# A backbone step on one core: weight loads behind two row gathers, three row buffers, projection and second norm by column halves

### Which function is being tuned?

```python
D_MODEL, N_EXPERTS, N_EXPERT_GROUPS, TOP_K, D_EXPERT = 1024, 16, 4, 2, 256

def _layer(x, mod, s0, grid_w, lp):
    sh1, sc1, gt1, sh2, sc2, gt2 = jnp.split(mod, 6, axis=-1)
    h = _rmsnorm(x, lp['norm1_g']) * (1 + sc1) + sh1
    mix, s_new = _token_mixers(h, s0, grid_w, lp)      # ends: concatenate([ya, yb, yc]) @ lp['w_out']
    x = x + gt1 * mix
    h = _rmsnorm(x, lp['norm2_g']) * (1 + sc2) + sh2
    x = x + gt2 * _moe(h, lp)
    return x, s_new

def _moe(h, lp):
    probs = jax.nn.softmax(ht @ lp['w_router'])
    # the two best experts of the best of four groups, gates = their shares
    def block(args):
        gu = jnp.einsum('td,edf->tef', hb, lp['moe_w_gu'])
        g_, u_ = jnp.split(gu, 2, axis=-1)
        act = jax.nn.silu(g_) * u_ * gb[..., None]
        return jnp.einsum('tef,efd->td', act, lp['moe_w_down'])
    ...
# at the end: y = _rmsnorm(x, final_g)
```

### Which lines change?

Four things are changed together. SyncE waits, after the gate and up weights of the first pair and the down weights of its first lane, until the rows of rounds 0 and 1 have landed, before it asks for any more weights. The gathers rotate through three buffers (the third is the residual's last tile, whose store GpSimd waits for), and GpSimd issues each one round earlier. The output projection signals each half of 512 columns; product, residual sum, square and norm go by halves, and the scaling by the modulation comes before the row factor. The first half of the last tile's projection weights' rows (`mix_first`) stands apart in `ORDER`, the transposed rows have two buffers, and the last steps are in another order. A semaphore is also folded into another one.

```diff
-                 ("mix", 4), ("router", 2), ("turn_h2", 3), ("h2", 4), ("router", 3), ("turn_h2", 4), ("router", 4)]
+                 ("mix_first", 4), ("turn_h2", 3), ("mix", 4), ("router", 2), ("router", 3), ("h2", 4), ("turn_h2", 4), ("router", 4)]
...
-        hrow = h2
+        hrow = [h2[:, 0, :], h2[:, 1, :], x1[:, NT - 1, :]]
...
-        h2T = take(D).rearrange("p (k q) -> p k q", k=KD)
+        h2T = [x.rearrange("p (k q) -> p k q", k=KD) for x in (take(D), rkvT[:, 2, :, :].rearrange("p k t -> p (k t)")[:, 0:D])]
...
                 for l in lanes:
+                    if i == 0 and l == 1:
+                        for r in range(2):
+                            sp.wait_ge(*at(f"rows_landed{r}", r))
                     sp.dma_start(wdn[buffer_of(i, l)].unsqueeze(1), ...
...
             def fetch_rows(i):
-                s = i % 2
-                if i >= 2:
-                    pool.wait_ge(*at("pe_did", ("turn_h", i - 2)))
+                s = i % 3
+                if i >= 3:
+                    pool.wait_ge(*at("pe_did", ("turn_h", i - 3)))
...
             def fetches(first, end, call):
-                for i in (first, first + 1):
+                for i in range(first, first + 3):
+                    if i == 2:
+                        pool.wait_ge(*at("sum_started"))
                     if i < end:
                         call(i, fetch_rows)
                 for i in range(first, end):
-                    if i + 2 < end:
-                        call(i + 2, fetch_rows)
+                    if i + 3 < end:
+                        call(i + 3, fetch_rows)
...
 # ScalarE
                 elif k == "mix":
-                    act.wait_ge(*at("dve_did", ("mix", t)))
...
-                    a.activation(h2[:, t % 2, :], x1[:, t, :], ACT.Square, accum_out=sumsq[:, 0, t:t + 1]).then_inc(...)
-                    a.activation(rstd[:, 0, t:t + 1], sumsq[:, 0, t:t + 1], ACT.Abs_reciprocal_sqrt, bias=eps[:, 0:1],
+                    for hf in range(2):
+                        act.wait_ge(*at("dve_did", ("mix", t, hf)))
...
+                        a.activation(squares, x1[:, t, hf * 512:(hf + 1) * 512], ACT.Square, accum_out=sumsq[:, 2 * hf, t:t + 1]) \
...
+                        if hf == 0:
+                            a.activation(rstd[:, 2, t:t + 1], sumsq[:, 0, t:t + 1], ACT.Identity, bias=eps[:, 0:1], scale=1.0 / D) \
...
+                    a.activation(rstd[:, 0, t:t + 1], sumsq[:, 2, t:t + 1], ACT.Abs_reciprocal_sqrt, bias=rstd[:, 2, t:t + 1],
...
 # VectorE
+            def scale_half(t, hf):
+                cs = slice(hf * 512, hf * 512 + 512)
+                after(("mix", t, hf))
...
+                v.tensor_tensor(h2[:, t % 2, cs], x1[:, t, cs], mods[:, SCALE2 - 1, min(t, 1), cs], ALU.mult) \
...
                     for hf in range(2):
-                        dve.wait_ge(*at("pe_did", ("mix", t)))
+                        dve.wait_ge(*at("pe_did", ("mix", t) if hf else ("mix_half", t)))
...
-                    v.tensor_tensor(x1[:, t, :], x1[:, t, :], mixed, ALU.add).then_inc(*did(("mix", t)))
+                        v.tensor_tensor(x1[:, t, cs], x1[:, t, cs], mixed[:, cs], ALU.add).then_inc(*did(("mix", t, hf)))
+                        if t:
+                            scale_half(t, hf)
...
-                    v.scalar_tensor_tensor(h2[:, t % 2, :], x1[:, t, :], rstd[:, 0, t:t + 1], mods[:, SCALE2 - 1, gi, :],
-                                           ALU.mult, ALU.mult).then_inc(*did(("h2_scaled", t)))
-                    after(("h2_scaled", t))
-                    v.tensor_tensor(h2[:, t % 2, :], h2[:, t % 2, :], mods[:, SHIFT2 - 1, gi, :], ALU.add).then_inc(*did(("h2", t)))
+                    for hf in range(2):
+                        cs = slice(hf * 512, hf * 512 + 512)
+                        after(("h2_scaled", t, hf))
+                        v.scalar_tensor_tensor(h2[:, t % 2, cs], h2[:, t % 2, cs], rstd[:, 0, t:t + 1], mods[:, SHIFT2 - 1, gi, cs],
+                                               ALU.mult, ALU.add).then_inc(*did(("h2", t) if hf else ("h2_half", t)))
...
 # TensorE
-                if part:
-                    x.then_inc(*did(("mix", t)))
+                    if part:
+                        x.then_inc(*did(("mix", t) if hf else ("mix_half", t)))
...
+                elif k == "mix_first":
+                    mix_part(t, 0)
                 elif k == "mix":
-                    if t:
+                    if t and t not in MIXED_ALONE:
                         mix_part(t, 0)
                     mix_part(t, 1)
                 elif k == "turn_h2":
-                    pe.wait_ge(*at("dve_did", ("h2", t)))
+                    pe.wait_ge(*at("dve_did", ("h2_half", t)))
...
                     for c in range(KD):
+                        if c == KD // 2:
+                            x.then_inc(*did(("turn_h2_half", t)))
+                            pe.wait_ge(*at("dve_did", ("h2", t)))
...
                         x = T_.transpose(ps[(1, 4)[c // 4]][:, ...], h2[:, t % 2, c * P:(c + 1) * P], ident[:, :])
...
                 elif k == "router":
                     pe.wait_ge(*at("act_did", ("h2", t)))
-                    pe.wait_ge(*at("dve_did", ("h2_T", t)))
...
                     for c in range(KD):
+                        if c == KD // 2:
+                            pe.wait_ge(*at("dve_did", ("h2_T", t)))
```

More of the change, by code:

```diff
@@ L263, in ada_mm @@
                 pe.wait_ge(*at("ada_b_landed"))
-                pe.wait_ge(*at("row_select", 1))
+                pe.wait_ge(*at("same", ("rows", 1)))
             nc.tensor.matmul(out, rowsel, adab[:, j, :], start=True, stop=False, skip_group_check=True)
@@ L1322, in build @@
         catA = take(2 * 4 * P).rearrange("p (s k q) -> p s k q", s=2, k=4)
-        h2T = take(D).rearrange("p (k q) -> p k q", k=KD)
+        h2T = [x.rearrange("p (k q) -> p k q", k=KD) for x in (take(D), rkvT[:, 2, :, :].rearrange("p k t -> p (k t)")[:, 0:D])]
         mixed = take(D)
+        squares = take(512)
         take = region(loraT[:, 0:2, :].rearrange("p a t -> p (a t)"))
@@ L1374, in build @@
                  ("head", 4), ("turn_h2", 1), ("h2", 2), ("mix", 3), ("router", 1), ("turn_a", 4), ("turn_h2", 2), ("h2", 3),
-                 ("mix", 4), ("router", 2), ("turn_h2", 3), ("h2", 4), ("router", 3), ("turn_h2", 4), ("router", 4)]
+                 ("mix_first", 4), ("turn_h2", 3), ("mix", 4), ("router", 2), ("router", 3), ("h2", 4), ("turn_h2", 4), ("router", 4)]
+        MIXED_ALONE = [t for k, t in ORDER if k == "mix_first"]
         def spare_rows(sp):
@@ L1388, in early_loads @@
             sp.dma_start(wout[:, 5:7, :], w[:, 1:3, :]).then_inc(*up16("w_out_rest"))
-        GATHERS = [f"{n}_landed{b}" for n in ("gu", "down") for b in range(2)] + ["rows_landed0", "rows_landed1", "row_added"]
+        GATHERS = [f"{n}_landed{b}" for n in ("gu", "down") for b in range(2)] + ["rows_landed0", "rows_landed1", "rows_landed2", "row_added"]
         def buffer_of(i, l):
@@ L1550, in fetch_rows @@
             def fetch_rows(i):
-                s = i % 2
-                if i >= 2:
-                    pool.wait_ge(*at("pe_did", ("turn_h", i - 2)))
-                g.indirect_dma_start(hrow[:, s, :], None, h_dram,
+                s = i % 3
+                if i >= 3:
+                    pool.wait_ge(*at("pe_did", ("turn_h", i - 3)))
+                g.indirect_dma_start(hrow[s], None, h_dram,
                                      bass.IndirectOffsetOnAxis(ap=token_u[:, i:i + 1], axis=0)).then_inc(*up16(f"rows_landed{s}", i))
@@ L1579, in fetches @@
                             pool.wait_ge(*at("spare_filled"))
-                            pool.wait_ge(*at("sum_started"))
                         call(i - 1, add_rows)
@@ L1594, in post_act @@
                 elif k == "mix":
-                    act.wait_ge(*at("dve_did", ("mix", t)))
[L1596 to L1601, removed]
-                    a.activation(rstd[:, 0, t:t + 1], sumsq[:, 0, t:t + 1], ACT.Abs_reciprocal_sqrt, bias=eps[:, 0:1],
+                    for hf in range(2):
+                        act.wait_ge(*at("dve_did", ("mix", t, hf)))
+                        if t or hf:
+                            act.wait_ge(*at("act_did", ("square", t, hf - 1) if hf else ("square", t - 1, 1)))
+                        a.activation(squares, x1[:, t, hf * 512:(hf + 1) * 512], ACT.Square, accum_out=sumsq[:, 2 * hf, t:t + 1]) \
+                            .then_inc(*up("act_did", ("square", t, hf)))
+                        act.wait_ge(*at("act_did", ("square", t, hf)))
+                        if hf == 0:
+                            a.activation(rstd[:, 2, t:t + 1], sumsq[:, 0, t:t + 1], ACT.Identity, bias=eps[:, 0:1], scale=1.0 / D) \
+                                .then_inc(*up("act_did", ("half_mean", t)))
+                    act.wait_ge(*at("act_did", ("half_mean", t)))
```

(72 more changed lines are left out.)

### What does the profiler show before the change?

The page is one execution under the profiler, slowest core; times in us unless marked ns, Lnnn a source line. Parts: engine busy times, 40 slices in busy tenths (PEclk is TensorE's granted clock), DMA queues, the critical chain, the costliest instruction groups (busy, mean ns, idle before and its releaser), DMA issues. The chain is left out here.

```text
span 888.2 us, 18486 instructions
## 1 busy us (share of the span) xinstructions
PE 747.3 (84%) x7710; PEld 453.2 (51%) x7710; DVE 477.1 (54%) x1051; ACT 262.4 (30%) x555; POOL 50.8 (6%) x89
## 2 busy tenths in 40 slices
PE   1889999999999759969898897999724999998960
PEld 1544555656555547757677784455521433333320
DVE  0221079965269878997989765353361233322332
ACT  1241113234463375655653630021100000000003
POOL 4000000000000000000000001000001121121110
PEclk9999999899999778978999999999755999998995
DMA  9892054134221001000000038512259599999857
GB/s 342 314 280 99 1 190 152 38 116 170 96 96 64 25 2 30 3 6 3 6 6 9 3 130 316 188 51 94 72 204 424 211 302 346 345 339 338 259 146 261
DMA packets 41036, 134.88 MB, mean 152 GB/s; under 512 B 6239, under 2 KB 8806, under 8 KB 36582
## 3 DMA queue, kind: packets, MB, share of 16 engines
q1 hardware_dynamic: 36676, 118.89, 36.3%
q0 software_dynamic: 4032, 14.68, 6.6%
q10 hardware_dynamic: 242, 0.08, 0.0%
HBM read 116.83 MB, written 17.33 MB: 151 GB/s over the span
## 5 line engine op out<-in xcount | busy, mean ns | idle before, releaser
L695 PE MATMUL banks<-arena 128*128 128x512 f32 x304 | 156.7, 597 | 0.0
L2026 PE MATMUL banks<-arena 128*64 128x512 f32 x448 | 100.9, 603 | 1.4 <-ACT arena L1616 0.8
L694 PEld LDWEIGHTS banks<-arena 128*128 128x128 f32 x304 | 56.9, 192 | 69.4 <-issue 69.2
L2026 PEld LDWEIGHTS banks<-arena 128*64 128x64 f32 x448 | 33.9, 139 | 65.2 <-issue 63.3
L694 PE MATMUL banks<-arena 128*128 128x128 f32 x304 | 60.6, 281 | 0.0
L1892 DVE TENSOR_TENSOR arena<-arena,banks 128x256 f32<-128x256 f32 x14 | 5.9, 421 | 87.7 <-ACT arena L1622 87.7
L552 DVE SCALAR_TENSOR_TENSOR arena<-arena 128x640 f32<-128x640 f32 x60 | 48.6, 873 | 0.0
L1622 ACT ACTIVATE arena<-banks 128x256 f32<-128x256 f32 x14 | 5.4, 384 | 140.1 <-PE banks L2026 140.1
L695 PEld LDWEIGHTS banks<-arena 128*128 128x128 f32 x304 | 46.6, 194 | 0.0
L2363 PE MATMUL banks<-arena 128*128 128x512 f32 x80 | 35.5, 597 | 7.8 <-ACT arena L211 6.2
L981 DVE TENSOR_TENSOR arena<-arena 128x30 f32<-128x30 f32 (+14 forms) x120 | 39.8, 332 | 4.1
(11 more groups left out here) (368 smaller groups left out, 1398.8 us busy)
## 6 DMA issues: line engine op xcount, KB each, us to landing
arena<-in_moe_w_gu_dram SPq DMA_DIRECT2D x16, 2048.0 KB, 13.7
arena<-in_ada_w_dram SPq DMA_DIRECT2D x11, 2048.0 KB, 8.9
arena<-in_w_in_dram SPq DMA_DIRECT2D x5, 2048.0 KB, 10.1
arena<-in_moe_w_down_dram SPq DMA_DIRECT2D x8, 1024.0 KB, 12.4
arena<-modulations SPq DMA_DIRECT2D x8, 512.0 KB, 7.7
catBC<-in_moe_w_down_dram SPq DMA_DIRECT2D x4, 1024.0 KB, 5.7
rkvT<-in_moe_w_down_dram SPq DMA_DIRECT2D x4, 1024.0 KB, 9.2
sum_rows<-arena SPq DMA_DIRECT2D x5, 512.0 KB, 2.6
```

The lines of the kernel that those rows point to most:

```text
L694: T_.matmul(ctx_[:, 0:P], w, h1T[:, k, 0:P], start=(k == 0), stop=(k == KD - 1))
L695: x = T_.matmul(lat[:, :], w, h1T[:, k, P:T], start=(k == 0), stop=(k == KD - 1))
L2026: x = T_.matmul(ps[2 + s][rows, :], hT[:, s, c, rows], wgu[buffer_of(i, l)][:, c, :], start=(c == 0), stop=(c == KD - 1))
```

### What were the times without the change?

| | us |
|---|---|
| time, median of three runs | 892.31 |
| the profiled execution, its own time | 890.01 |
| its span in the trace | 888.2 |
| TensorE (PE) busy in the span | 747.3 |
| VectorE (DVE) busy | 477.1 |
| ScalarE (ACT) busy | 262.4 |

### What happened to the run time?

The kernel now needs 2.2% less time.

After the change the kernel takes 872.05 us (median of four runs, 871.35 to 873.19) against 891.71 us before (four runs). The ratio is 0.9781, with a 95% interval of 0.9764 to 0.9798: 19.7 us less. The profiled execution took 872.2 us with a span of 870.4 us; before it was 890.01 and 888.2, so the two traces have to account for 17.8 us.

What follows compares the result with a forecast made beforehand. TensorE was taken to bound the output projection, a chain of small steps the routing, TensorE with the weight stream behind it the expert rounds. Gains of 5 + 6 + 6 = 17 us gave 875 us, between 869 and 882.

Steps and rivals of the forecast that it cites:

- The chain behind the projection: Last tile, projection to router: working by column halves ends the router near 636.5 us; 5 us gained, 4 if clock falls.
- The first gather: First expert round: with 5 MB of weights ahead instead of 12, rows arrive near 672 us, not 678.26; 6 us gained.
- The later rounds: Later expert rounds: a third buffer issues gathers about 12 us earlier; 6.3 us, plus 2 clock, less 2 weights; 6 gained.
- The way to a slower kernel: Gathers still land at 678, held-back 7 MB end near 697 or later, later loads slip: 895 us; chance of slower 0.03.

Runs made afterwards that it cites:

- the kernel with the wait after 6 MB: The changed kernel with SyncE's wait one load later, so 6 MB instead of 5 are asked for ahead of the first gathers: 874.56 us, ratio 0.9799.

### Why the prediction held in sum, and where its terms missed

The forecast was 875 us, from three terms of 5, 6 and 6 us. Measured are 872.05 us: 19.7 us less by the medians, 17.8 by the two traces. The main cause is that TensorE waits less for gathered rows: its first rows come 7.3 us sooner behind the last router, and in the later rounds, where it no longer waits for any, 6.7 us went; beside these stands a shorter chain up to the last router, 3.8 us net. Taking one piece away at a time shows that each piece bears its own term: without SyncE's wait 7.0 us come back from the last router on, with two row buffers 7.5 from the first rows on, with the projection and norm whole 5.4 ahead of the last router's end, of which 1.2 are a clock that happened to fall earlier there.

- *The chain behind the projection, 5 us, or 4 if the clock falls as before.* This is the gain up to the end of the last router. The chain from the projection's second half to the last router product shrank from 9.62 to 4.67 us, as foreseen. Over the stretch from the first router product to the last it is 4.22 us, and 0.44 are lost ahead of the stretch, so the last router ends 3.8 us sooner. The term was over-sized by the clock, for which the forecast had named 4 us but put 5 into the sum: the router's product took 3.59 us, as it had at 3.56 before, against 1.85 at the full clock. Less idle time did not keep the clock up: TensorE was busy for 12.15 of the 12.16 us from 622.00 to 634.16, at the end with two router products and a transposition, and from 634.16 on its granted clock was 0.50, the lower level of 1.2 GHz.
- *The first gather, 6 us.* It was 7.32. Holding back 7 MB so that only 5 stand ahead of the gather did what was foreseen; the term that missed is the landing time. It was put at 5.7 us, the fastest gather of the kernel before, and here it was 4.3. Why is open: that fastest gather too, issued at 691.67 us, ran beside nearly idle engines (DMA share 0.18 from 690 to 700), while here the last of the 5 MB landed only at 665.2, 2.4 us after the gather's issue. The next three gathers took 5.6 to 5.8 us.
- *The later rounds, 6 us.* This term was two waits of TensorE for rows, 2.13 and 4.17 us, and 2 for the low clock behind the second, less 2 for weights that then come last. The second wait went, and with it the low clock, which had cost 2.7 us (granted 0.61 from 812.70 to 820.20; 18.76 us between two gate and up products, less a round of 11.90 and the wait of 4.17). The first wait was priced too high: before, the weights of that round landed at 789.3 us and its product began at 789.56, so the rows alone did not hold it up. The round shrank from 13.98 to 12.88 us, by 1.1, and is bound by its weights still. At the last gate and up product weights took 0.4 us back, and 0.8 were lost in the first round and at the end. In all 6.7 us; that it came so near to 6 is misses in both directions that cancel. The gathers did not become faster on the whole: they take 10.3 us in the median (11.2 before) and up to 18.6. Before, the two late ones were issued 14.8 and 15.2 us ahead of their turn and took 16.9 and 19.3; with three buffers the same two were issued 26.2 and 27.3 us ahead, more than any gather takes.
- *The way to a slower kernel, 895 us: the 7 MB held back land too late.* The last of them landed at 694.1 us, later than the 690 of the forecast: it had put 18 us for them from 672 on, and they took 22.7 from 671.39 (at the 388 GB/s that it reckoned with, 7.34 million bytes are 18.9 already). No harm came of it: the gate and up weights of the second pair had landed at 688.1, the product that first reads them began at 693.37 without a wait, and the down weights are read later still.

The forecast spoke of the gather as standing behind 12 MB. In the trace of before it overtakes some of them: the rows were used at 678.26 us, the last weights landed at 690.1. The Trainium skill, "DMA: Bandwidth & Descriptors", section "Queues, rings and completion order", says that each DMA engine takes turns between the queues that have work for it, a packet at a time. The traces agree as far as this, that the loads and the gathers go through two queues (q1 and q0 in the profile) and the later request was served first; how the turns are shared, no run here measured.

### What carries over to other kernels?

When a small transfer on the critical path is issued into a stream of large loads that are wanted much later, hold back those loads until the small one has landed: here 7 MB waited, TensorE had its first rows 7 us sooner, and the stream could afford it, since before the change its engines stood nearly idle from 689 us until buffers came free at 699. Where a latency under load (up to 19.3 us here) is longer than the time by which the transfer is issued ahead (some 15 us with two buffers), one more buffer (some 26 us) hides it and needs no faster transfer. And before a wait is priced, see what else its successor waits for: removing one of 2.13 us for rows gained 1.1 here, as weights for the same round landed just as late. Look at which bytes are due when, by the time at which the engine first reads them.

### What did the runs show of the hardware that was not expected?

TensorE's stalls of the kind that the profile calls "issue" (it waits for nothing that the profile shows) differ between the traces, up to a point to which all six kernels have the same code but for the name of a semaphore. Two lines of the timeline of the kernel before, one of the kernel after and one of the kernel with the wait after 6 MB:

```profile
536.95 0.34 PE L1182 MATMUL banks<-arena 128*64 128x64 f32 x4 [2.67 <-issue]
...
544.31 7.11 PE L1952 MATMUL banks<-arena,catBC 128*128 128x512 f32 x16 [1.09 <-issue]
```

```profile
543.13 9.80 PE L1973 MATMUL banks<-arena,catBC 128*128 128x512 f32 x16 [4.89 <-issue]
```

```profile
542.79 7.10 PE L1973 MATMUL banks<-arena,catBC 128*128 128x512 f32 x16 [0.93 <-issue]
```

Before, the gaps are 2.67 us in the scans and 1.09 at the first projection product; after, 4.89 at the projection, and its 16 products, at a lower clock behind the gap, take 9.80 us against 7.11. The scans of the kernel after, whose code is the same, end some 5 us sooner (their last transposes start at 537.94, before at 542.92), and the stall takes it back: the first router product starts at 593.99 against 593.55. Over the six traces it starts between 590.96 and 595.79 us. A difference of 2 us between two kernels is therefore read from the stretch that was changed, not from the whole time. With one trace of each kernel it is open whether the stalls go with the program or with the single execution. One transfer of 0.02 MB of the queue that the profile calls "instruction" lies in or shortly ahead of each of these gaps (from about 534.25 and 542.0 us before, 538.75 after, 540.0 with the wait after 6 MB), while weights keep the DMA engines busy (share 0.98 from 531 to 545 us, before); whether the gaps wait for it, no run tried.
